# The second MLP's up tiles multiplied in two halves of 256 tokens in one PSUM bank

## The edit

In the second MLP (`m == 1`) all up tiles but the first are multiplied by a new function. It takes 256 tokens through all 24 products, then the other 256 into the other half of the same bank, each product with a weight load of its own. The wait for `w_lo` stands before the first half's third group. The bank is passed on once, after the last matmul of the second half.

```diff
+        def up_halves_pe(pe, t, o, free):
+
+            pe.wait_ge(whi_ready, t.of(1, 1))
+            pe.wait_ge(*free)
+            bank = ps_g[o % 2]
+            high, low = w_hi[:, t.rep % 2], w_lo[:, t.rep % 2]
+            for half in range(2):
+                cols = slice(HALF * half, HALF * half + HALF)
+                for k in range(KT):
+                    nc.tensor.matmul(bank[:, cols], high[:, k], h_hi[:, k, cols], start=(half == 0 and k == 0),
+                                     stop=False, skip_group_check=True)
+                for k in range(KT):
+                    nc.tensor.matmul(bank[:, cols], high[:, k], h_lo[:, k, cols], start=False, stop=False,
+                                     skip_group_check=True)
+                if not half:
+                    pe.wait_ge(wlo_ready, t.of(1, 1))
+                for k in range(KT):
+                    ins = nc.tensor.matmul(bank[:, cols], low[:, k], h_hi[:, k, cols], start=False,
+                                           stop=(half == 1 and k == KT - 1), skip_group_check=True)
+            ins.then_inc(tile_used, 1)
+
         def ffn_pe(pe, m, T, n, R, Q):
...
+                            elif m == 1:
+                                up_halves_pe(pe, t, k, (relu_done, before(u)))
                             else:
                                 gemm(pe, t, k, h_rhs, ALL, True, True, None, (relu_done, before(u)))
```

## The program it belongs to

```python
def squared_relu_mlp(h, w1, w2):
    a = jax.nn.relu(h @ w1)
    return (a * a) @ w2

def first_block(x, norm_gains, ...):
    for layer in range(DEPTH):                      # DEPTH = 2
        h = rmsnorm(x, norm_gains[layer, 0])
        x = x + (stick_breaking_mixer(h, ...) if layer % 2 == 0 else hgrn2_mixer(h, ...))
        h = rmsnorm(x, norm_gains[layer, 1])
        x = x + squared_relu_mlp(h, mlp_w1[layer], mlp_w2[layer])   # w1: 1024 x 4096, w2: 4096 x 1024
    return x
```

## Baseline

| | |
|---|---|
| time, median of 3 runs | 1783.08 us (1781.44 to 1783.15) |
| span of the profiled execution | 1780.6 us |
| TensorE matmul busy | 1760.9 us (99%), 9800 matmuls |
| TensorE weight load busy | 1365.0 us (77%), 9800 loads |
| VectorE, ScalarE, GpSimd busy | 1036.1, 887.4, 892.5 us |
| chain that ended last | PE 88%, DVE 6%, ACT 4%, issue 2% |

### Profiler output for the unedited kernel

One profiled execution on the slowest core, in us unless ns is written; L12 is line 12 of the kernel. 1 busy time (PEld: TensorE's weight loads), 2 busy tenths in 40 slices (PEclk: granted clock), 3 DMA queues, 4 the chain that ended last, 5 costly groups with the idle time before them and its releaser, 6 DMA issues.

```text
span 1780.6 us, 28765 instructions
## 1 busy us (share of the span) xinstructions
PE 1760.9 (99%) x9800; PEld 1365.0 (77%) x9800; DVE 1036.1 (58%) x1654; ACT 887.4 (50%) x1374; POOL 892.5 (50%) x1087
## 2 busy tenths in 40 slices
PE   8999999999999999999999999999999999999999
PEld 5666678888888888888778888888776777777777
DVE  6677667621563378898776313643646565745462
ACT  6777754422343356766454213433466565556561
POOL 5333336655666534444266655666544436444443
PEclk9999999999999999999999999999999999999999
DMA  5111224433443232222245324433222222222212
GB/s 188 60 60 48 70 61 165 166 110 97 147 167 116 94 95 72 73 71 71 72 137 172 129 94 142 165 127 97 74 81 61 72 70 84 83 72 72 72 60 95
DMA packets 49636, 176.41 MB, mean 99 GB/s; under 512 B 5632, under 2 KB 5760, under 8 KB 49536
## 3 DMA queue, kind: packets, MB, share of 16 engines
q1 hardware_dynamic: 42192, 148.36, 26.2%
q10 hardware_dynamic: 7344, 26.74, 4.2%
HBM read 172.98 MB, written 2.10 MB: 98 GB/s over the span
## 4 chain that ended last, share of the span: by engine, by line
PE 88%; DVE 6%; ACT 4%; issue 2%; POOL 1%; DMA 0%; SPq 0%; ACTq 0%; DVEq 0%; POOLq 0%
PE ps_g L248 19%; PE ps_g L255 18%; PE ps_g L252 18%; PE ps_zt L248 7%; PE ps_zt L252 7%; PE ps_zt L255 7%; PE ps_s L1995 1%; PE ps_s L421 1%; PE ps_zt L528 1%; PE ps_o L538 1%; PE ps_zt L2050 1%; PE ps_o L2068 1%; PE ps_zt L1349 1%; PE ps_zt L519 1%; DVE h_lo L308 1%
## 5 line engine op out<-in xcount | busy, mean ns | idle before, releaser
L228 POOL TENSOR_TENSOR w_lo<-raw,w_hi 128x256 fp32r<-128x256 f32 x936 | 766.5, 849 | 729.9 <-ACT w_hi L220 728.8
L220 ACT ACTIVATE w_hi<-raw 128x1024 fp32r<-128x1024 f32 x272 | 286.6, 1054 | 335.7 <-PE ps_zt L255 247.0
L248 PE MATMUL ps_g<-h_hi,w_hi 128*128 128x512 f32 x1208 | 329.8, 408 | 0.6 <-DVE scr L2233 0.6
L255 PE MATMUL ps_g<-h_hi,w_lo 128*128 128x512 f32 x1208 | 308.2, 390 | 1.7 <-POOL w_lo L228 1.7
L252 PE MATMUL ps_g<-h_lo,w_hi 128*128 128x512 f32 x1208 | 308.6, 391 | 0.0
L248 PEld LDWEIGHTS ps_g<-h_hi,w_hi 128*128 128x128 f32 x1208 | 220.6, 189 | 68.3 <-issue 25.8
L255 PEld LDWEIGHTS ps_g<-h_hi,w_lo 128*128 128x128 f32 x1208 | 226.5, 188 | 50.9 <-POOL w_lo L228 3.3
L252 PEld LDWEIGHTS ps_g<-h_lo,w_hi 128*128 128x128 f32 x1208 | 227.2, 188 | 49.1 <-issue 0.2
L365 DVE TENSOR_TENSOR scr<-ps_zt,scr 128x512 f32<-128x512 f32 x32 | 22.1, 692 | 255.1 <-PE ps_zt L255 255.1
L1193 ACT ACTIVATE scr<-ps_g 128x512 f32<-128x512 f32 x64 | 38.3, 598 | 188.2 <-PE ps_g L255 188.2
L248 PE MATMUL ps_zt<-a_hi,w_hi 128*128 128x512 f32 x512 | 128.6, 393 | 0.0
(11 more groups left out here) (250 smaller groups left out, 2383.6 us busy)
## 6 DMA issues: line engine op xcount, KB each, us to landing
raw<-weights SPq DMA_DIRECT2D x271, 512.0 KB, 3.5
scr<-ada_weights ACTq DMA_DIRECT2D x48, 512.0 KB, 4.6
x<-x_tiles SPq DMA_DIRECT2D x8, 256.0 KB, 5.3
y<-x SPq DMA_DIRECT2D x8, 256.0 KB, 3.0
scr<-csil_dram ACTq DMA_DIRECT2D x2, 512.0 KB, 5.1
lvmask<-level_masks SPq DMA_DIRECT2D x1, 960.0 KB, 9.2
raw<-weights ACTq DMA_DIRECT2D x1, 512.0 KB, 3.9
mats<-squares SPq DMA_DIRECT2D x1, 448.0 KB, 7.3
```

Source lines behind the costliest of these rows:

```text
L220: nc.scalar.activation(w_hi[:, t.rep % 2], raw[:, raw_slot(t)], ACT.Copy).then_inc(whi_ready, 1)
L228: ins = nc.gpsimd.tensor_tensor(w_lo[:, t.rep % 2, ks], raw[:, raw_slot(t), ks], w_hi[:, t.rep % 2, ks].bitcast(F32), ALU.subtract)
L248: nc.tensor.matmul(bank[:], w_hi[:, t.rep % 2, kk], rhs(k)[0], start=(first and n == 0), stop=False)
L255: ins = nc.tensor.matmul(bank[:], w_lo[:, t.rep % 2, kk], rhs(k)[0], start=False, stop=(last and n == len(kts) - 1))
```

## On the chip

The kernel now needs 0.58% more time.

The changed kernel takes 1792.57 us (median of 4 runs, 1792.14 to 1793.55); the kernel before took 1782.3 us beside it (1781.44 to 1783.15). The ratio is 1.0058 with a 95% interval of 1.0046 to 1.0070: slower by 0.6%, about 10.3 us. Executions of one kernel fall in two groups some 1 to 2 us apart, with a mean granted clock of 1.000 and 0.999 (the kernel before beside the experiments: 1780.9 to 1781.1 us and 1782.5 to 1782.7 us), and in the slower ones that were profiled, the kernel before among them, the mean granted clock of the stretch from 40 to 60 us is 0.91, long before the changed tiles.

The account below looks back on a forecast made before the run. TensorE was taken to set the time in the second MLP's up tiles. About 2 us back from pairs and 1 to 2 us of waits summed to about zero; 1 us for loops gave 1784 us, range 1779 to 1796.

Parts of the forecast that it names:

- the rival: Second MLP's up tiles: 14 ns on top belongs to each pair, not its columns; adds 10.4 us, 1793.5 us; slower had 0.35.
- main term: Second MLP's 31 up tiles: pairs of 256 columns follow 112 ns apart, a tile takes 5.38 us, about 2 us given back.
- the distance between pairs: Halved up tiles: whether a pair follows another in 113 ns; taken as 112 ns from the mixer's fp32 matmuls of 128 columns.
- the term of -2 us: Second MLP's 31 up tiles: 48 pairs at 112 ns make 5.38 us a tile, giving back about 2 us.
- The wait for the low weights: Halved up tiles: wait stands 1.81 us into a tile, not 3.63; three to six late tiles cost 1 to 2 us.
- Longer loops: Halved up tiles: loops twice as long add 1 us.

## Afterwards

### Why the kernel became slower, and where the prediction missed the size

The time stayed within the predicted range (1779 to 1796 us) but at its far end: 1784 us was predicted, 1792.57 us measured, and slower by over 0.2% had been given a chance of 0.35 only. The range held because its top had been drawn to take in the rival; the sum that gave 1784 us had its main term with the wrong sign.

**The main cause.** In the 31 up tiles of the second MLP that the change cuts in halves, an fp32r matmul of 256 columns with its weight load takes 120.0 ns in a stream, more than half of the 226.7 ns that one of 512 columns takes. A tile of 48 such pairs needs 5.76 us in place of 5.44, and 31 tiles lose 9.9 us by this; the trace shows 10.07 us lost in these tiles, and no more than 0.1 us elsewhere. TensorE runs through them without a gap but for 0.28 us, at a granted clock of 1.00, so nothing can hide the loss.

**The step that failed: the distance between pairs.** I had taken 112 ns for a pair of 256 columns from fp32 matmuls of 128 columns in the mixer, by which a tile of halves would take 5.38 us and the change would give back 2 us. That row could not carry this. With the up tiles in four pieces of 128 fp32r columns, pairs stood 111.6 ns apart although only 53.3 ns of columns are in one: about 112 ns is a floor for matmuls with 4-byte operands and a full 128x128 load, not the price of what they stream. Passes of fp32 with 256 columns were 215.8 ns apart, 2.5 ns over their streaming, so the row was also of a form that pays less on top than fp32r. In its place the trace of the changed kernel shows 120.0 ns: the term of -2 us was in fact +9.9 us.

**The rival was right in size, and for fp32r nearly in kind.** The streaming time of a matmul is here one column per cycle at 2.4 GHz, 213.3 ns for 512; from 384 to 512 columns the distance grew by 53.6 ns, 0.42 ns a column, which is that rate. I had named as the strongest other way that the 14 ns on top of 512 columns belong to the pair, 10.4 us and 1793.5 us. Measured distances over the streaming time in fp32r are 13.4 ns at 512 columns, 13.1 at 384, 11.3 at 288 and 13.4 at 256: much the same from 256 to 512 columns. Pieces of 288 and 224 columns were forecast from 13.3 ns a pair and the floor at 13.5 us more, and their tiles took 12.4 us more. With the first MLP in halves too the kernel lost 20.0 us over 62 tiles, at equal granted clock. As a cost of any pair whatever its format the rival does not hold: in bf16 halving cost nothing in the pairs (below).

**The wait for the low weights** was put at 1 to 2 us. It cost 0.28 us: in the trace four of the 31 tiles had their low weights late, by 0.03 to 0.10 us, and with the wait moved from the 16th to the 32nd pair the tiles took 0.27 us less and the kernel 1792.53 us, the same. Three to six late tiles was right, but each was late by less than the 0.3 us that I had read from a row: a changed tile is 0.33 us longer, and in the latest one GpSimd ended 1.86 us after the tile's first matmul, where it had been 2.08 us in that row.

**Longer loops**, put at 1 us, cost nothing that the trace shows. The profile has 0.5 us of idle time for issue before the new loads, but that is idle time of the weight load. The only matmul group in these tiles that ran long and did not follow a late GpSimd group is the very first (0.39 us over the others), and in the kernel before the same place was as long (0.44 us over).

**What the 13 ns are stays open.** At 512 columns it is not the bank: with matmuls alternating between two banks the pairs stayed 227 ns apart. There it is not the length of the load either: with loads of half the columns they were 230.1 ns apart. Neither was tried at 256 columns. It is not new weights: with each weight loaded twice in a row halves stayed at 120.0 ns. It does depend on the format. With the operands read as bf16, whose load record is 97 ns in place of 190, the distances are 226.6 ns at 512 columns, 113.4 at 256 and 57.5 at 128, so in bf16 the time on top falls with the columns (13.3, 6.7 and 4 ns) and halving is free. Whether fp32r loses its 6.7 ns at 256 columns to its longer load or to its arithmetic was not separated, since weights and tokens changed format together, and one load for two matmuls was not tried.

Two things in the traces point at the load without proving it. In the changed tiles the weight loads lie without a gap (busy for 178.9 of 179.2 us, before 139.9 of 169.1), and fp32r is slower than bf16 where its load record is longer than the distance between pairs (191 against 120 ns at 256 columns) and not where it is shorter (188 against 227 ns at 512). And the floor of 111.6 ns is not one of 4-byte operands as such. In the kernel before, fp32 passes with loads of 64x64 go in turn to four quarters of the array; timeline of TensorE:

```profile
1325.79 0.23 PE L2034 MATMUL ps_o<-scr 64*64 64x64 f32 x2
1325.80 0.22 PE L2034 MATMUL ps_zt<-scr 64*64 64x64 f32 x2
1325.85 0.22 PE L2034 MATMUL ps_o<-scr 64*64 64x64 f32 x2
```

From 1325.79 to 1326.61 fourteen such rounds of four start, 59 ns a round, so each quarter takes a new load and a pass every 59 ns, with 4-byte weights.

The Trainium skill, page "TensorE: Matmul & The Clock Gate", section "LDWEIGHTS (loading the stationary operand)", has a load take its columns divided by 1.2 in ns, by my estimate 107 ns for 128 columns. The floor of 111.6 ns here is 5 ns above that, and was seen with 4-byte operands only.

The same page of the Trainium skill, section "Back-to-back issue gap", gives columns at 2.4 GHz plus 2.5 ns for the isolated gap of a matmul, without a budget for its weight load, by my estimate 109 ns at 256 columns. The fp32 passes here agree if each column is counted as two cycles (213.3 + 2.5), the fp32r pairs don't (120.0).

The section "Weight-path perf modes — Fast Weight Load (FWL) and DoubleRow" of that page of the Trainium skill says that the fast load is on for 128 weights in a format other than fp32. The load records of 97 ns in bf16 against 190 ns fit that; no run here shows the mode itself.

No version beats the kernel before. All widths below 512 that were tried with all products kept were slower, and 512 columns fill the bank.

### What to carry to other kernels

When a stream of matmuls is cut into narrower ones, price the cut by the distance between starts at the new width in the same number format; in fp32r a pair with a full load cost its columns at 2.4 GHz plus 11 to 13 ns, and hardly under 111.6 ns (111.3 at 224 columns), so 512 columns took 226.7 ns and two times 256 took 240. A row whose matmul might sit on such a floor says nothing of what the columns cost. Cut a tile only where something is gained that TensorE waits for; here it waited for next to nothing, and every nanosecond per pair showed in the end.

### What the runs showed of the hardware that was not expected

- An fp32 product is two passes with a weight load each, two cycles a column each: 215.8 ns a pass of 256 columns, 431.6 ns a product, against 120.0 ns in fp32r.
- bf16 read with a stride of two elements is no faster than fp32r at 512 columns (226.6 against 226.7 ns), a little faster at 256 (113.4 against 120.0), and at 128 twice as fast (57.5 against 111.6).
- Loads of 64 columns in place of 128 made pairs of 512 tokens 3.4 ns longer, although the load record fell from 188 to 134 ns.
- In fp32r the first eight pairs after a change to a wider piece took up to 0.07 us longer (1.46 against 1.39 us at 384 columns, 1.07 against 1.05 us at 288), and the first eight after a change from 384 to 128 columns 0.05 us less (0.84 against 0.89 us).
